# Expert weights of a mixture-of-experts block streamed in four units of 4 MB, swiglu rows turned by 64x64 products

### What does this kernel compute?

```python
def clamped_swiglu(gu):
    gate, up = jnp.split(gu, 2, axis=-1)
    gate = jnp.minimum(gate, SWIGLU_LIMIT)
    up = jnp.clip(up, -SWIGLU_LIMIT, SWIGLU_LIMIT)
    return gate * jax.nn.sigmoid(gate * SWIGLU_ALPHA) * (up + 1.0)

def moe_ffn(h, router_w, router_b, w_gu, b_gu, w_dn, b_dn):
    ...
    logits = (hf @ router_w + router_b).astype(jnp.float32)
    top_v, top_e = lax.top_k(logits, TOP_K)
    gates = jax.nn.softmax(top_v, axis=-1)
    ...
    def expert_block(args):
        xb, e = args
        gu = xb @ w_gu[e] + b_gu[e]
        return clamped_swiglu(gu) @ w_dn[e] + b_dn[e]
    ...
```

### What does the change do?

A unit becomes 4 MB: two for gate-and-up and one for down per expert, each partition 32 KB in one piece. There are four buffers, three in `early` and the whole of `ring`; `spare` is no longer one. Row order in the contraction follows the new layout (every fourth row of 512 for gate-and-up, every eighth of 1024 for down), so the rows of swiglu are turned by sixteen products of 64x64 with an identity instead of four 128x128 transposes. The turn of the expert before stands in the middle of the second unit's products. Two buffers are filled at the first point during attention, one at the second, and one when the last projection is done. The overflow passes, which these inputs do not enter, follow suit.

```diff
...
 CAP = 64
-UNITS = 9
-UW = 4 * D
+UNITS = 4
+UW = 8 * D
 EPS = 1e-6
...
     def gu_unit(e, q):
-        return a["w_gate_up"][e, 2 * P * q:2 * P * (q + 1), :].rearrange("(p k) n -> p k n", k=2)
-
-    def dn_unit(e, j):
-        return a["w_down"][e, 4 * P * j:4 * P * (j + 1), :].rearrange("(p k) n -> p k n", k=4)
+        return a["w_gate_up"][e, 4 * P * q:4 * P * (q + 1), :].rearrange("(p k) n -> p k n", k=4)
+
+    def dn_unit(e):
+        return a["w_down"][e, :, :].rearrange("(p k) n -> p k n", k=8)
     stream = []
...
     for e in range(NE + 1):
...
             GU_AT[e] = len(stream)
-            stream += [gu_unit(e, q) for q in range(4)]
+            stream += [gu_unit(e, q) for q in range(2)]
         if e:
             DN_AT[e - 1] = len(stream)
-            stream += [dn_unit(e - 1, j) for j in range(2)]
+            stream.append(dn_unit(e - 1))
...
         X = sb("X", [P, TT, D])
-        spare = sb("spare", [P, UW])
+        spare = sb("spare", [P, 4 * D])
         hT = spare[:, 0:KT * SEQ].rearrange("p (a b) -> p a b", b=SEQ)
...
         gg, uu, sg, hh = M(512), M(512), M(512), M(512)
-        hTt = M(4, P)
+        hTt = M(KT, CAP)
         ys = M(512)
...
         btmp, bmid = early[0:B3, bt0:bt0 + D], early[0:B3, bt0 + D:bt0 + D + D // 2].bitcast(bf16)
-        units = [early[:, UW * i:UW * (i + 1)] for i in range(6)] + [rflat[:, UW * i:UW * (i + 1)] for i in range(2)] + [spare[:, :]]
+        units = [early[:, UW * i:UW * (i + 1)] for i in range(3)] + [rflat]
         assert len(units) == UNITS
...
                     sp.wait_ge(s["mixed"], 4)
-                    for i in range(4):
+                    for i in range(2):
                         unit(i)
                 if n == DN_BEFORE:
-                    for i in range(4, 6):
-                        unit(i)
+                    unit(2)
                     sp.dma_start(fgb, a["final_norm_g"].rearrange("(o d) -> o d", o=1).to_broadcast([P, D])).then_inc(s["fg_in"], 16)
...
             sp.wait_ge(s["proj_done"], N_END)
-            for n in range(6, 8):
-                unit(n)
-            sp.wait_ge(s["lg_mm"], 2)
-            for n in range(8, len(stream)):
+            for n in range(3, len(stream)):
                 unit(n)
...
             def x_rows(k):
-                return slice(2 * P * (k // 2) + k % 2, 2 * P * (k // 2 + 1), 2)
+                return slice(4 * P * (k // 4) + k % 4, 4 * P * (k // 4 + 1), 4)
             def gather_mm():
                 for k in range(KT):
...
                 for c in range(4):
                     mm(PB[c // 2][64 * (c % 2):64 * (c % 2) + CAP, :], bselv[0:3 * NE, (e % 4) * CAP:(e % 4 + 1) * CAP], bspl[:, c * 512:(c + 1) * 512], True, False)
-            def gu_unit_mm(w, e, q):
-                for k in range(2 * q, 2 * q + 2):
+            def gu_unit_mm(w, e, ks):
+                for k in ks:
                     for c in range(4):
-                        o = (k % 2) * 2 * D + c * 512
+                        o = (k % 4) * 2 * D + c * 512
                         last = mm(PB[c // 2][64 * (c % 2):64 * (c % 2) + CAP, :], xg[:, k, e % 2, :], w[:, o:o + 512], False, k == KT - 1)
...
             def turn_h():
-                for k in range(4):
-                    last = tr(PB[2][:, k * P:(k + 1) * P], hh[:, k:512:4])
+                for k in range(KT):
+                    for g in range(2):
+                        r = slice(CAP * g, CAP * g + CAP)
+                        last = mm(PB[2][r, k * CAP:(k + 1) * CAP], hh[r, k:512:KT], C[r, K_ID + CAP * g:K_ID + CAP * g + CAP])
                 return last
             def dn_bias(e):
                 for c in range(2):
                     mm(PB[3][64 * c:64 * c + CAP, :], bselv[0:3 * NE, (e % 4) * CAP:(e % 4 + 1) * CAP], bspl[:, 2 * D + c * 512:2 * D + (c + 1) * 512], True, False)
-            def dn_unit_mm(w, j):
-                for k in range(4):
+            def dn_unit_mm(w):
+                for k in range(KT):
                     for c in range(2):
                         o = k * D + c * 512
-                        last = mm(PB[3][64 * c:64 * c + CAP, :], hTt[:, k, j * CAP:(j + 1) * CAP], w[:, o:o + 512], False, j == 1 and k == 3)
+                        last = mm(PB[3][64 * c:64 * c + CAP, :], hTt[:, k, :], w[:, o:o + 512], False, k == KT - 1)
                 return last
             def turn_gates():
...
                 gu_bias(e)
-                for q in range(4):
-                    if q == 3 and e:
-                        turn(e - 1)
+                for q in range(2):
                     n = GU_AT[e] + q
                     pe.wait_ge(unit_in[n % UNITS], 16 * (n // UNITS + 1))
-                    gu_unit_mm(units[n % UNITS], e, q).then_inc(s["unit_used"], 1)
+                    if q and e:
+                        gu_unit_mm(units[n % UNITS], e, range(4, 6))
+                        turn(e - 1)
+                        gu_unit_mm(units[n % UNITS], e, range(6, 8)).then_inc(s["unit_used"], 1)
+                    else:
+                        gu_unit_mm(units[n % UNITS], e, range(4 * q, 4 * q + 4)).then_inc(s["unit_used"], 1)
             def turn(e):
...
                 dn_bias(e)
-                for j in range(2):
-                    n = DN_AT[e] + j
-                    pe.wait_ge(unit_in[n % UNITS], 16 * (n // UNITS + 1))
-                    dn_unit_mm(units[n % UNITS], j).then_inc(s["unit_used"], 1)
+                n = DN_AT[e]
+                pe.wait_ge(unit_in[n % UNITS], 16 * (n // UNITS + 1))
+                dn_unit_mm(units[n % UNITS]).then_inc(s["unit_used"], 1)
             def scatter_mm(e, landed):
                 for tt in range(TT):
...
             act.dma_start(w_bn[:, :, 2 * HEADS:], cols(w_in, C_NG, n=3 * HEADS)).then_inc(s["wba_in"], 16)
-            act.dma_start(gainF[:, :].rearrange("p (q k) -> p q k", k=2), a["ffn_norm_g"].rearrange("o (q p k) -> p (o q) k", p=P, k=2)).then_inc(s["gf_in"], 16)
+            act.dma_start(gainF[:, :].rearrange("p (q k) -> p q k", k=4), a["ffn_norm_g"].rearrange("o (q p k) -> p (o q) k", p=P, k=4)).then_inc(s["gf_in"], 16)
             for t in range(TT):
...
                     sigmoid(e + 1)
-                act.wait_ge(s["unit_used"], DN_AT[e] + 2)
+                act.wait_ge(s["unit_used"], DN_AT[e] + 1)
                 if e:
...
             def select(e):
                 if e >= 4:
-                    dve.wait_ge(s["unit_used"], DN_AT[e - 4] + 2)
+                    dve.wait_ge(s["unit_used"], DN_AT[e - 4] + 1)
                 selector(e % 4, slice(K_SEL + e, K_SEL + e + 1)).then_inc(s["bsel_ok"], 1)
             def tokens(p):
...
             def swiglu(e):
-                dve.wait_ge(s["unit_used"], GU_AT[e] + 4)
+                dve.wait_ge(s["unit_used"], GU_AT[e] + 2)
                 ts(gg, PB[0], LIMIT, ALU.min).then_inc(s["act_g"], 1)
...
```

More of the change, by code:

```diff
@@ L450, in _ @@
                         sp.wait_ge(s["x_done"], p * NE + e + 1)
-                        for q in range(4):
-                            w = a["w_gate_up"][bass.ds(e, 1), 2 * P * q:2 * P * (q + 1), :].rearrange("o (p k) n -> (o p) k n", k=2)
-                            sp.dma_start(units[q].rearrange("p (k n) -> p k n", k=2), w).then_inc(s["x_w"], 16)
-                        for j in range(2):
-                            w = a["w_down"][bass.ds(e, 1), 4 * P * j:4 * P * (j + 1), :].rearrange("o (p k) n -> (o p) k n", k=4)
-                            sp.dma_start(units[4 + j].rearrange("p (k n) -> p k n", k=4), w).then_inc(s["x_w"], 16)
+                        for q in range(2):
+                            w = a["w_gate_up"][bass.ds(e, 1), 4 * P * q:4 * P * (q + 1), :].rearrange("o (p k) n -> (o p) k n", k=4)
+                            sp.dma_start(units[q].rearrange("p (k n) -> p k n", k=4), w).then_inc(s["x_w"], 16)
+                        w = a["w_down"][bass.ds(e, 1), :, :].rearrange("o (p k) n -> (o p) k n", k=8)
+                        sp.dma_start(units[2].rearrange("p (k n) -> p k n", k=8), w).then_inc(s["x_w"], 16)
             for t in range(TT):
@@ L989, in _ @@
                         n = 2 * i + e
-                        pe.wait_ge(s["x_w"], 96 * n + 96)
+                        pe.wait_ge(s["x_w"], 48 * n + 48)
                         gu_bias(e)
-                        for q in range(4):
-                            last = gu_unit_mm(units[q], e, q)
+                        for q in range(2):
+                            last = gu_unit_mm(units[q], e, range(4 * q, 4 * q + 4))
                         last.then_inc(s["x_gu"], 1)
                         pe.wait_ge(s["x_h"], n + 1)
+                        mm(PB[2][:, 0:P], ident, ident)
                         turn_h().then_inc(s["x_ht"], 1)
@@ L998, in _ @@
                         dn_bias(e)
-                        for j in range(2):
-                            last = dn_unit_mm(units[4 + j], j)
-                        last.then_inc(s["x_y"], 1)
```

(1 more changed line is left out.)

### Where does the old version spend its time?

The page is one execution under the profiler, slowest core; times in us unless marked ns, Lnnn a source line. Parts: engine busy times, 40 slices in busy tenths (PEclk is TensorE's granted clock), DMA queues, the critical chain, the costliest instruction groups (busy, mean ns, idle before and its releaser), DMA issues.

```text
span 1559.8 us, 17329 instructions
## 1 busy us (share of the span) xinstructions
PE 1454.0 (93%) x7440; PEld 837.9 (54%) x7440; DVE 429.7 (28%) x815; ACT 214.9 (14%) x422; POOL 91.6 (6%) x84
## 2 busy tenths in 40 slices
PE   8999999999979998999999989989989989989986
PEld 6887899988767887444334323323323323323322
DVE  3554323214242222221222212212212212212213
ACT  3124122121133112000000000000000000000001
POOL 1112111100340000000000000000000000000000
PEclk9999999999999999999999999999999999999999
DMA  7343221225411681899999999999999999999994
GB/s 250 118 151 108 82 82 55 82 91 160 155 65 54 214 353 70 355 429 429 429 428 429 428 429 430 429 429 429 429 428 428 429 428 429 429 430 429 429 428 203
DMA packets 92030, 471.03 MB, mean 302 GB/s; under 512 B 8203, under 2 KB 63844, under 8 KB 67380
## 3 DMA queue, kind: packets, MB, share of 16 engines
q1 hardware_dynamic: 88644, 468.48, 73.7%
q0 software_dynamic: 656, 1.27, 0.3%
q10 hardware_dynamic: 2656, 0.19, 0.1%
HBM read 468.85 MB, written 1.05 MB: 301 GB/s over the span
## 4 chain that ended last, share of the span: by engine, by line
PE 60%; DMA 33%; DVE 4%; ACT 2%; issue 1%; DVEq 0%; ACTq 0%; SPq 0%
PE psum L466 58%; DMA early<-in_w_gate_up 19%; DMA ring<-in_w_gate_up 7%; DMA early<-in_w_down 5%; PE psum L470 2%; DVE early L1277 1%; DMA spare<-in_w_in 1%; ACT big L1009 1%; DVE small L1518 1%; DMA early<-in_mem 0%; DVE early L1283 0%; ACT early L1009 0%; DVE early L1280 0%; DVE small L1280 0%; ACT stat L1009 0%
## 5 line engine op out<-in xcount | busy, mean ns | idle before, releaser
L466 PE MATMUL psum<-early,big 128*64 128x512 f32 (+1 forms) x2096 | 467.3, 590 | 40.1 <-DMA early<-in_w_down 19.8
L466 PEld LDWEIGHTS psum<-early,big 128*64 128x64 f32 (+1 forms) x2096 | 146.0, 138 | 324.3 <-issue 242.7
L466 PE MATMUL psum<-spare,ring 128*128 128x256 f32 x1088 | 259.8, 388 | 6.2 <-ACT early L1009 5.2
L466 PEld LDWEIGHTS psum<-spare,ring 128*128 128x128 f32 x1088 | 203.1, 194 | 35.1 <-ACT early L1009 5.6
L466 PE MATMUL psum<-ring,big 128*64 128x512 f32 (+1 forms) x864 | 194.7, 548 | 13.4 <-DMA ring<-in_w_gate_up 8.0
L1280 DVE TENSOR_SCALAR big<-psum 128x512 f32<-128x512 f32 x64 | 41.2, 686 | 478.4 <-PE psum L466 478.4
L1009 ACT ACTIVATE big<-psum 128x512 f32<-128x512 f32 x108 | 62.6, 596 | 766.4 <-PE psum L466 397.2
L1277 DVE TENSOR_TENSOR X<-X,psum 128x1024 f32<-128x1024 f32 (+1 forms) x72 | 80.8, 1159 | 235.7 <-PE psum L466 235.7
L466 PEld LDWEIGHTS psum<-ring,big 128*64 128x64 f32 (+1 forms) x864 | 81.9, 148 | 110.6 <-issue 78.3
L466 PE MATMUL psum<-big 128*128 128x128 f32 (+1 forms) x768 | 128.1, 395 | 1.4 <-ACT big L1009 1.4
L466 PE MATMUL psum<-early 128*128 128x128 f32 (+3 forms) x830 | 113.5, 284 | 0.7 <-ACT early L1009 0.6
(11 more groups left out here) (152 smaller groups left out, 728.6 us busy)
## 6 DMA issues: line engine op xcount, KB each, us to landing
early<-in_w_gate_up SPq DMA_DIRECT2D x86, 2048.0 KB, 38.7
early<-in_w_down SPq DMA_DIRECT2D x43, 2048.0 KB, 40.2
ring<-in_w_gate_up SPq DMA_DIRECT2D x32, 2048.0 KB, 39.1
ring<-in_w_in SPq DMA_DIRECT2D x34, 1024.0 KB, 5.1
spare<-in_w_down SPq DMA_DIRECT2D x11, 2048.0 KB, 39.4
ring<-in_w_down SPq DMA_DIRECT2D x10, 2048.0 KB, 40.2
spare<-in_w_gate_up SPq DMA_DIRECT2D x10, 2048.0 KB, 37.5
ring<-in_xattn_w_kv SPq DMA_DIRECT2D x4, 1024.0 KB, 5.0
```

Of the source, the lines that this page charges most:

```text
L466: return pe.matmul(out, lhsT, rhs, start=start, stop=stop)
```

### How long did it take before?

| what | value |
|---|---|
| median of three runs | 1561.73 us |
| profiled execution: its own time, its span | 1561.57 us, 1559.8 us |
| PE busy, share of the span | 1454.0 us, 93% |
| weight loads of PE busy | 837.9 us |
| VectorE busy | 429.7 us |
| ScalarE busy | 214.9 us |
| queue q1, whole span: packets, MB, share of 16 engines | 88644, 468.48 MB, 73.7% |
| chain that ended last: PE, DMA | 60%, 33% |
| PE busy from 1000 to 1200 us | 184.58 of 200 us |
| granted clock of TensorE in that stretch | 1.00 |

### What was predicted before the run?

The prediction took the kernel as bound by the expert weight transfer from about 640 to 1534 us. Plus 8.5 (start), plus 3.4 (end) and minus 8 us (rate) made plus 4 on 1561.7: 1565 us, range 1556.5 to 1573.5.

### What happened to the run time?

The edit cost 2.1% of the run time.

| | before | after |
|---|---|---|
| median | 1561.76 us (4 runs) | 1594.34 us (4 runs) |
| ratio to before | | 1.0209, 95% interval 1.0191 to 1.0227 |
| profiled execution: span | 1559.8 us | 1591.9 us |
| PE busy | 1454.0 us, 93% | 1544.3 us, 97% |
| chain that ended last | PE 60%, DMA 33% | PE 92%, DMA 1% |

The change makes the kernel 32.6 us slower. First the slices of after on the page, each 39.8 us: PE is at 9 through the whole expert stage, and the GB/s line, which was flat at 428 to 430, now has dips.

The account below looks back on a forecast made before the run.

Parts of the forecast that it names:

- terms of the stream: Expert weight transfer: when the stream restarts after its prefetch, its rate, and what follows its last bytes.
- The 8%: Expert stage, about 640 to 1534 us: PE, the next busiest after the weight queue, idles about 8% of it.
- new turns: Turn of the swiglu rows: 64x64 turns replace four products in 0.75 us and stay hidden behind weight landings.
- Start: Stream's restart after prefetch: 2.1 MB missing costs 4.9 us, first release comes 3.65 us later; together plus 8.5 us.
- Rate: Weight stream: 32 KB pieces bring 429 to about 433 GB/s, minus 8 us over 900 us, less certain than other terms.
- End: Last-but-one down projection: all of it waits for one 4 MB landing, plus 3.4 us.
- Sum: Whole kernel: start, end and rate together give plus 4 us on 1561.7.
- The ring of four units is deep enough: Weight buffers in the expert stage: the ring of units is deep enough both before and after the change.
- The worst case named: Whole kernel: if packet size gives nothing, the time is 1573 us.

### Why was the prediction wrong?

The forecast was 1565 us, between 1556.5 and 1573.5; measured were 1594.34 us. The direction held, the size did not. The forecast had the direction from terms of the stream, and the stream was no longer the bound, so that much was luck.

**The cause of the 32.6 us.** PE (TensorE) became the bound, in the main by loads of its stationary operand that read float32 columns four or eight apart. The gather's 32 loads and products rose from 4.04 to 7.73 us, as its columns now lie 16 bytes apart and not 8. The turn of the swiglu rows, now 64x64 products with columns 32 bytes apart, rose from 0.75 to 2.14 us. With only these two put into the kernel before, which keeps its nine 2 MB units, the kernel took 1593.92 us, ratio 1.0210 (1.0193 to 1.0227): the full loss. With both taken out of the changed kernel it took 1566.35 us. Of the 104 us that they add to PE's work, 91 us (16 x 3.7 + 32 x 0.99) are the step of the columns and 13 us (32 x 0.40) the sixteen small products in place of four transposes.

**The step that failed.** The prediction said that PE idled about 8% of the expert stage, and that the new turns "replace four products in 0.75 us and stay hidden behind weight landings". They were given no duration of their own. And the gather was given none at all, because the diff changes only the step in `x_rows`, while the products that use it stay as written. Both run once per expert or per pair. The 8% holds for 1000 to 1200 us only; over all of the stretch, 640 to 1534 us, PE idled 59.2 of 894 us, 6.6%. Columns: stretch, its length, PE busy, then loads, VectorE, ScalarE and GpSimd, granted clock, DMA share, GB/s.

```profile
640.00:1534.00 894.00, 834.79 (x4100) 313.85 (x4096) 200.53 (x360) 63.98 (x108) 0.00 (x0) 1.00 1.01 428
```

The sum that was missing is PE's need beside the stream's. A pair of experts moves 25.2 MB, 58.7 us at 429 GB/s. PE's timeline after the change repeats for a pair in 59.4 us without one wait, from the scatter at 1005.14 us to that at 1064.54 us:

```profile
1005.14 1.99 PE L461 MATMUL psum<-big 64*128 64x512 f32 x8
...
1064.54 1.99 PE L461 MATMUL psum<-big 64*128 64x512 f32 x8
```

The excess of 0.7 us a pair explains only 16 x 0.7 = 11 us. The rest is a head start that PE does not have. From the first gather, whose rows before and after are

```profile
628.96 3.92 PE L466 MATMUL psum<-big 128*128 128x128 f32 x32
627.94 7.52 PE L461 MATMUL psum<-big 128*128 128x128 f32 x32
```

to the end of the last down projection (1547.65 and 1579.76 us), the kernel before took 918.7 us and the changed one 951.8 us. Before, that is 57.4 us a pair, less than the stream's 58.7, because 18.9 MB of weights lay in the buffers before the first of them was released; over sixteen pairs that is 21 us. PE has to work through all sixteen pairs: 16 x 59.4 = 950 us. So of the 104 us added, some 71 us went into time in which PE had waited, and 33 us showed.

**Why neither addition has a price of its own.** With the gather's step alone put back the changed kernel took 1567.94 us, with the turn alone put back 1570.88 us, with both 1566.35 us. By the ratios to the kernel before, either takes away 21 to 23 us, and the second then only 1.6 to 4.5 us. Either brings PE's need below the stream (59.4 - 3.7 = 55.7 us, 59.4 - 2.8 = 56.6 us a pair); beyond that the stream sets the time.

**The step of the columns more than the number of products.** With neighbouring columns and the same sixteen small products, the turn took 1.15 us and the gather 3.84 us. The gather's duration by its step in bytes is thus 3.84 us at 4, 4.04 us at 8 and 7.73 us at 16. The Trainium skill, in "Advanced Engine Details and Errata", section "SBUF Cachelines", says that SBUF has lines of 16 bytes and that at least two accesses have to fall on one line to hide the latency. The trace of the gather agrees: two float32 columns per line cost 5% over four, one per line doubles the time. In the old turn's transposes one column per line costs less, as the last section shows.

**What of the forecast held.** These terms were made for a kernel bound by its stream, and the changed kernel with the two PE parts taken out is that one.
- Start: 8.5 us, of which 3.65 us for a later first release. It came 3.4 us later relative to the first gather. The other 4.9 us, for 2.1 MB less prefetched, follow from the bytes and were not measured alone.
- Rate: 429 to about 433 GB/s, from a fixed cost per packet. Measured were 432 GB/s at 100.1% of the engines. Spread over the packets of 700 to 1500 us, the engines' busy share gives an estimated 615 ns for 16 KB and 1218 ns for 32 KB, 12 ns less than twice 615, so the saving lies in the packets' own time, near the 14 ns of the forecast. What a unit's completion adds was not run alone.
- End: the last down projection 3.4 us later relative to the landing of the weights before it. With both parts put back, it starts 13.4 us after the last-but-one down projection could start on its 4 MB unit (1530.05 to 1543.42 us). Before, it starts 9.9 us after that projection's second 2 MB unit was there (1530.67 to 1540.61 us): 3.4 us more, as forecast.
- Sum: plus 4 us. Measured: ratio 1.0044 (1.0029 to 1.0058), 6.9 us on 1560.0 us. In the two traces the stretch from the first gather to the end of the last down projection is 5.8 us longer (924.5 and 918.7 us). The start and the end have their forecast sizes in it, so the rate gave back 6 us and not 8.
- The ring of four units is deep enough: with PE below the stream, the DMA engines are full from 700 to 1500 us.

**The range.** The worst case named, 1573 us, was worked out with the stream as the bound throughout. The case that PE passes it was not among the cases, though PE was at 92 to 93% in that stretch, so the range was too narrow by its construction.

### What carries over to other kernels?

Where one engine is at 92% behind a bound, add up what the change puts on that engine before asking anything else. Compare one period with the period of the bound (here 59.4 against 58.7 us), and the whole stage with the time that it takes now (950 against 918.7 us), as a prefetch helps only a kernel that is bound by its stream. Up to there the work is free, and beyond it every microsecond counts. A layout change reaches every reader of the data: go through all access patterns whose step follows from it, here the gather's stationary operand, although its products are not in the diff. When 32 KB pieces force a step of four or eight float32 columns on PE's loads, the pieces' gain of 0.7% in stream rate has to be weighed against loads that take twice the time.

### What did the hardware show that was not expected?

- The gather's loads take twice the time when their step goes from 8 to 16 bytes, with nearly nothing from 4 to 8 bytes. The old turn's 128x128 transposes also take their rows at a step of 16 bytes, and they are slowed less: four of their loads take 0.56 us, against 0.42 us for four loads of the same size with neighbouring columns (the transposes of the gates). Why they take a third longer and not twice as long was not tried. Before the change, then the gates' transposes after it:

```profile
1107.82 0.56 PEld L470 LDWEIGHTS psum<-C,big 128*128 128x128 f32 x4 [0.81 <-issue]
...
1112.67 0.42 PEld L465 LDWEIGHTS psum<-C,big 128*128 128x128 f32 x4
```

- Waits for the coarser units can cost clock. After a wait of 2.57 us in the kernel with neighbouring columns, the 16 records of weight products that take 3.65 us elsewhere took 5.35 us, at a mean granted clock of 0.68 over that stretch, part of it at 1.2 GHz and not 2.4:

```profile
1112.30:1117.60 5.30, 5.24 (x16) 1.43 (x16) 0.00 (x0) 0.00 (x0) 0.00 (x0) 0.68 0.99 427
```

  The length of the wait does not decide it here. In the kernel with both PE parts taken out, thirteen such groups of 16 follow a wait of 2.4 to 2.6 us; seven took 5.1 to 5.35 us and six 3.65 us. Below are one of the six and, from the kernel with only the gather put back, a slow group after a shorter wait:

```profile
1286.09 3.65 PE L461 MATMUL psum<-early,big 128*64 128x512 f32 x16 [2.63 <-DMA early<-in_w_gate_up]
...
1169.07 5.35 PE L461 MATMUL psum<-early,big 128*64 128x512 f32 x16 [2.32 <-DMA early<-in_w_gate_up]
```

  While the stream is the bound, the 1.7 us need not cost time. At 1520.35 us in the kernel with both PE parts taken out a slow group came after the last long wait, and the down projection behind it, at 1530.05 us, still waited for its own unit.
